# Square sums of the first RMS norm: seven GpSimd additions become four VectorE additions

**Trace summary.** How to read it: one execution, slowest core, us unless ns; L and a number is a source line. 1 busy time by engine, 2 the same in 40 slices (tenths; PEclk the granted TensorE clock), 3 DMA queues, 4 the chain that set the end, 5 groups by cost and what they waited for, 6 DMA issues and landing times.

```text
span 3389.2 us, 44160 instructions
## 1 busy us (share of the span) xinstructions
PE 3354.1 (99%) x17976; PEld 2887.2 (85%) x17976; DVE 2047.5 (60%) x1889; ACT 1618.1 (48%) x1632; POOL 128.7 (4%) x89
## 2 busy tenths in 40 slices
PE   7999999999999999999999999999999999999999
PEld 7998888888888998888888888989989888888887
DVE  5765565556556656656655656567777555555555
ACT  4554544444445464544444445336644544444443
POOL 2120000000000010000000000010020000000000
PEclk9999999999999999999999999999999999999999
DMA  6435555555554435555555554533354455555554
GB/s 244 144 137 182 184 193 186 186 186 189 193 188 177 149 122 188 181 192 189 188 186 186 186 191 158 187 125 137 136 193 157 159 189 186 188 192 189 186 192 167
DMA packets 85990, 600.52 MB, mean 177 GB/s; under 512 B 9392, under 2 KB 11488, under 8 KB 14192
## 3 DMA queue, kind: packets, MB, share of 16 engines
q1 hardware_dynamic: 84128, 591.43, 48.4%
q0 software_dynamic: 1744, 7.34, 0.6%
HBM read 596.64 MB, written 2.10 MB: 177 GB/s over the span
## 4 chain that ended last, share of the span: by engine, by line
PE 95%; DVE 2%; ACT 1%; DMA 1%; POOL 0%; issue 0%; SPq 0%; POOLq 0%; DVEq 0%
PE ps L499 24%; PE ps L501 24%; PE ps L500 24%; PE ps L467 6%; PE ps L468 6%; PE ps L469 6%; PE ps L508 2%; DVE w_lo L1657 1%; DMA w_raw<-in_weights 1%; PE ps L591 0%; PE ps L580 0%; PE ps L662 0%; POOL square_sums L385 0%; ACT scores_h L1157 0%; PE ps L550 0%; DVE scores_h L1749 0%
## 5 line engine op out<-in xcount | busy, mean ns | idle before, releaser
L1136 ACT ACTIVATE w_hi<-w_raw 128x2048 fp32r<-128x2048 f32 x558 | 1067.0, 1914 | 1145.0 <-DMA w_raw<-in_weights 1144.9
L1657 DVE TENSOR_TENSOR w_lo<-w_raw,w_hi 128x2048 fp32r<-128x2048 f32 x558 | 1281.1, 2300 | 497.2 <-ACT w_hi L1136 496.3
L499 PE MATMUL ps<-w_hi,actb_hi 128*128 128x512 f32 x1920 | 749.4, 390 | 0.0
L501 PE MATMUL ps<-w_lo,actb_hi 128*128 128x512 f32 x1920 | 747.1, 389 | 0.0
L500 PE MATMUL ps<-w_hi,actb_lo 128*128 128x512 f32 x1920 | 747.1, 389 | 0.0
L467 PE MATMUL ps<-act_hi,w_hi 128*128 128x256 f32 x1728 | 502.9, 291 | 14.2 <-DVE act_lo L1674 9.1
L468 PE MATMUL ps<-act_lo,w_hi 128*128 128x256 f32 x1728 | 492.5, 285 | 0.0
L469 PE MATMUL ps<-act_hi,w_lo 128*128 128x256 f32 x1728 | 492.3, 285 | 0.0
L499 PE MATMUL ps<-w_hi,h_hi 128*128 128x512 f32 x1216 | 476.4, 392 | 0.0
L501 PE MATMUL ps<-w_lo,h_hi 128*128 128x512 f32 x1216 | 473.4, 389 | 0.0
L500 PE MATMUL ps<-w_hi,h_lo 128*128 128x512 f32 x1216 | 473.3, 389 | 0.0
(11 more groups left out here) (327 smaller groups left out, 2730.2 us busy)
## 6 DMA issues: line engine op xcount, KB each, us to landing
w_raw<-in_weights SPq DMA_DIRECT2D x558, 1024.0 KB, 4.8
w_raw<-in_weights SPq DMA_DIRECT2D x4, 512.0 KB, 8.2
x_features<-in_xT SPq DMA_DIRECT2D x4, 512.0 KB, 8.5
x_stream<-in_x POOLq DMA_DIRECT2D x1, 2048.0 KB, 11.0
mem_sb<-in_mem POOLq DMA_DIRECT2D x4, 512.0 KB, 4.8
out_x<-x_stream SPq DMA_DIRECT2D x4, 512.0 KB, 2.8
w_s_sb<-in_w_s POOLq DMA_DIRECT2D x2, 512.0 KB, 7.6
consts_sb<-in_consts POOLq DMA_DIRECT2D x1, 686.5 KB, 8.5
```

The costliest lines, as they stand in the source:

```text
L499: mm(o, a_hi, hi, start=first and c == 0, stop=False)
L501: end = mm(o, a_hi, lo, start=False, stop=last and c == 3)
L1136: A(w_hi[:, s], w_raw[:, s], ACT.Identity).then_inc(hi_done, 1)
L1657: tt(w_lo[:, s], w_raw[:, s], hi_of(w_hi[:, s]), ALU.subtract).then_inc(w_ready, 1)
```

**Starting point.**

- median of 3 runs: 3391.1 us (3389.21 to 3391.74)
- profiled execution: time, span: 3391.03 us, 3389.2 us
- granted TensorE clock, mean: 0.996
- TensorE matmul busy: 3354.1 us, 99%
- VectorE busy: 2047.5 us, 60%
- ScalarE busy: 1618.1 us, 48%
- GpSimd busy: 128.7 us, 4%

**Task.**

```python
def rms_norm(x, g):
    xf = x.astype(jnp.float32)
    y = xf * lax.rsqrt(jnp.mean(xf * xf, axis=-1, keepdims=True) + EPS)
    return (y * g.astype(jnp.float32)).astype(x.dtype)

def first_block(x, norm1_g, w_in, ...):
    for l in range(DEPTH):                      # DEPTH = 2
        h = rms_norm(x, norm1_g[l])
        q, k, v, gu, gv = jnp.split(h @ w_in[l], splits, axis=-1)
...
        x = x + mixed @ w_o[l]
        x = x + conv_gated_ffn(rms_norm(x, norm2_g[l]), w_up[l], conv_w[l], conv_b[l], w_down[l])
    return x
```

**Change tried.** The seven GpSimd additions of 128 x 512 are gone. VectorE, behind the w_lo of piece 1 and ahead of the w_lo of piece 2, adds the four parts of the squares into the first one (three additions of 128 x 1024, each waiting for the one before) and then folds that to 128 x 512 in a fourth addition. The semaphore `x_summed` now counts 1 here instead of 7, so all later counts on it shift by 6.

```diff
@@ gpsimd
-            for i in range(7):
-                pool.wait_ge(first_squares, (i + 1) // 2 + 1)
-                if i:
-                    pool.wait_ge(x_summed, i)
-                G.tensor_tensor(sqa[:], sqa[:] if i else sq_x[:, 0:2], sq_x[:, 2 * i + 2:2 * i + 4],
-                                ALU.add).then_inc(x_summed, 1)
             pool.wait_ge(acc_free, 4 + 2)
             pool.dma_start(xs[:], x.rearrange("(b p) d -> p b d", p=P)).then_inc(x_tokens_in, 16)
             for l in range(LAYERS):
-                W0, N0, SQ0, SU0 = l * IN1, l * NORMS + 1, l * SQUARED, l * SUMMED + 7
+                W0, N0, SQ0, SU0 = l * IN1, l * NORMS + 1, l * SQUARED, l * SUMMED + 1
...
@@ vector
             dve.wait_ge(hi_done, 2)
             tt(w_lo[:, 1, half:], w_raw[:, 1, half:], hi_of(w_hi[:, 1, half:]), ALU.subtract).then_inc(w_ready, 1)
+            for j in range(1, 4):
+                dve.wait_ge(first_squares, j + 1)
+                step(tt(sq_x[:, 0:4], sq_x[:, 0:4], sq_x[:, 4 * j:4 * j + 4], ALU.add))
+            tt(sqa[:], sq_x[:, 0:2], sq_x[:, 2:4], ALU.add).then_inc(x_summed, 1)
             for l in range(LAYERS):
```

More of the change, by code:

```diff
@@ L418, in _ @@
                     add_squares(SQ0 + 4, SU0 + 3, i, proj[:, U1 + 2 * i:U1 + 2 * i + 2], N0 + 3)
-            N0, SQ0, SU0 = LAYERS * NORMS + 1, LAYERS * SQUARED, LAYERS * SUMMED + 7
+            N0, SQ0, SU0 = LAYERS * NORMS + 1, LAYERS * SQUARED, LAYERS * SUMMED + 1
             pool.wait_ge(added, S_OUT2 - 4)
@@ L598, in _ @@
             for l in range(LAYERS):
-                P0, N0, S0, A0, SU0 = l * LAYER_PIECES, l * NORMS + 1, l * 2, l * PREPS, l * SUMMED + 7
+                P0, N0, S0, A0, SU0 = l * LAYER_PIECES, l * NORMS + 1, l * 2, l * PREPS, l * SUMMED + 1
                 W0, D0 = l * IN1, l * LAYER_SUMS + 1
@@ L794, in _ @@
                         x_quarter(j - 1, D2 + j, A0 + 3 * KC + 4 * max(j - 2, 0))
-            N0, S0, A0, B0, SU0 = LAYERS * NORMS + 1, LAYERS * 2, LAYERS * PREPS, LAYERS * 2, LAYERS * SUMMED + 7
+            N0, S0, A0, B0, SU0 = LAYERS * NORMS + 1, LAYERS * 2, LAYERS * PREPS, LAYERS * 2, LAYERS * SUMMED + 1
             def dt_products():
```

**Forecast.** The prediction took TensorE to bound the kernel: 7.4 us of waiting and 2.3 us of half clock gone, 0.7 us more ahead of piece 2, so 9.0 us less, 3382.1 us, range 3379.5 to 3385.0.

**After the run.** Run time stayed within half a per cent, down by 0.27%.

The changed kernel takes 3382.98 us (median of 11 runs, 3381.17 to 3384.2), the kernel before beside it 3391.74 us (11 runs, 3389.21 to 3393.65). The ratio is 0.9973, with a 95% interval of [0.9966, 0.9981]: 8.8 us less. The profiled execution of the changed kernel took 3384.2 us, the longest of its eleven; its span is 3382.4 us, against 3389.2 us before.

The account below looks back on a forecast made before the run.

Parts of the forecast that it names:

- The wait of 7.4 us goes: TensorE's 7.4 us wait for the GpSimd additions disappears, as the sums are there at about 23.4 us, ahead of 31.1.
- The half clock behind that wait goes, worth 2.3 us: Totals and part of piece 3 ran 4.59 us at half clock; at full clock about 2.3 us, so 2.3 us gone.
- An addition of 128x1024 costs what the subtraction of that size does, 1.22 us, and the last one half; the w_lo of piece 2 starts 0.7 us late: On VectorE, 1.22 us per large addition, half for the last; sums at about 23.4 us, w_lo of piece 2 0.7 us late.
- TensorE's wait ahead of piece 2 grows from 1.1 to 1.8 us, and the clock holds: TensorE waits 1.8 instead of 1.1 us for the w_lo of piece 2, costing 0.7 us, without a clock drop.
- the forecast's worst case: The 1.8 us pause halves the clock through pieces 2 and 3 and the totals: about 3 us loss, 3394 us; slower 0.03.
- its milder adverse case: The clock drops behind the pause ahead of piece 2 for only some 4.6 us, costing 2.3 us: 3384.4 us, within 0.2%.
- Nothing later takes it back: After the totals the 9.0 us gain stays: TensorE is 99% busy; factor, copies and x load move earlier with the totals.

**Why the prediction was right, and where two steps of it missed.**

The main cause is shown: TensorE stood still for 7.4 us because seven additions on GpSimd, 24.4 to 38.35 us, were the last thing that the totals of the first norm needed (four matmuls, which add the square sums over the partitions), and TensorE, which takes its queue in order, was through with all that stood ahead of the totals at about 31.1 us. With the additions on VectorE they are done at 23.54 us, no wait stands ahead of the totals, and the kernel takes 3382.98 instead of 3391.74 us, 8.8 us less (ratio 0.9973, 95% interval [0.9966, 0.9981]). TensorE's matmuls are busy for 99% of the program, so what is saved at its head arrives at the end almost whole. The forecast was 3382.1 us, with a range of 3379.5 to 3385.0. (Weights come in pieces of 1 MB, counted from 0, and TensorE needs the w_lo of each, the rounding remainder that VectorE makes; piece 2 stands just ahead of the totals and piece 3 just behind.)

Point by point:

- *The wait of 7.4 us goes.* Right. That it hangs on the moment of the sums is shown by moving that moment in three ways. With the same seven GpSimd additions only started earlier, the sums were ready at 34.02 us, the wait was 3.2 us and the kernel took 3388.04 us. With four larger additions on GpSimd, 37.47 us, 6.4 us and 3391.38 us. With seven small ones on VectorE, 23.69 us, no wait, and 3385.53 and 3385.21 us in two series (the kernel before took 3391.69 us beside the first three of these times and 3392.06 us beside the last). So the gain needs neither larger instructions nor a VectorE undisturbed by GpSimd: in the run with the early start the w_lo of pieces 2 to 4 took 8.89 us, exactly as before, and the wait still fell by 4.2 us.
- *The half clock behind that wait goes, worth 2.3 us.* Right: the four totals took 1.02 us instead of 2.04, and the stretch with totals and piece 3 has a granted clock of 1.00 instead of 0.51 at its start. From the first of the totals to the copy of piece 3 it was 6.81 us instead of 8.98, so 2.2 us came back. The forecast took half of the time at half clock; the matmuls of a piece stood 0.21 us apart there and 0.12 us at full clock, a little less than twice.
- *An addition of 128x1024 costs what the subtraction of that size does, 1.22 us, and the last one half; the w_lo of piece 2 starts 0.7 us late.* Right: 3.74 us for three and 0.69 us for the last. The w_lo starts at 23.46 instead of 22.71 us, and piece 2 at 25.80 instead of 25.06.
- *TensorE's wait ahead of piece 2 grows from 1.1 to 1.8 us, and the clock holds.* This step missed in the traced execution. The wait was 2.27 us there, because TensorE was also through with piece 1 about 0.4 us sooner, and the clock then was 0.50 for 3.10 us of piece 2. From the start of its first matmul to that of its last, piece 2 took 7.11 us instead of 5.74: 1.4 us lost. It ended within piece 2, not after piece 3 as in the forecast's worst case (3394 us). The forecast had named such a drop as its milder adverse case, with 2.3 us, and not counted on it. In a second trace of the same kernel the pause was 2.20 us and the clock stayed at 1.00. So this term differs from execution to execution.
- *Nothing later takes it back.* This step missed by 0.8 us. By the copies of finished pieces, whose starts follow TensorE, the changed kernel was 7.62 us ahead of the one before up to about 92 us in the first trace and 6.80 us ahead at 130 us; in the second trace it was 9.27 and 8.45 us. In between VectorE stood behind GpSimd, and TensorE then waited for a w_lo (the last section). In the first trace it was 6.8 us at the end (span 3382.4 against 3389.2 us).

The sum of the forecast is 7.4 + 2.3 - 0.7 = 9.0 us. With the 2.2 us that came back, and the 0.8 us given back later, it is 8.1 us, and with the drop in piece 2 it is 6.7 us, close to the 6.8 us of the first trace, which was the slowest of its eleven executions. The measured median of 8.8 us lies above both. That it came within 0.3 us of the forecast is in part luck: two losses of 0.8 and 1.4 us were not in the sum, and single executions of the changed kernel spread over 3 us.

What stays open: four additions were 1.5 us faster than seven where both ran on one chip, with overlapping intervals. In the traces of the two series piece 2 starts 0.15 and 0.56 us later with seven, and in every run some 0.4 us more of the time lies outside the span (2.2 against 1.8 us); the rest has no cause shown. And splitting the four around the w_lo of piece 2 brought the pause down to 1.0 us but no shorter median (3383.27 us). How often the clock falls behind a pause of two to three microseconds was not counted over runs. The mean granted clock of the changed kernel's runs, 0.998 in the two fastest and 0.996 in the three slowest of eleven, shows that the clock differs from run to run, but not where.

On the engines themselves the Trainium skill, "GPSIMD Engine Reference", section "4.1 Engine selection", says that elementwise work with two inputs belongs on VectorE, as GpSimd is about twice as slow at it. This trace agrees: 128x512 took 1.26 us on GpSimd where nothing disturbed it and 0.69 us on VectorE, 1.8 times. But the factor alone does not make the gain. Of the 14.8 us by which the sums came earlier, 5.3 us are the earlier start (19.07 instead of 24.41 us) and 9.5 us the shorter chain (4.47 instead of 13.94 us). GpSimd started late because it stood in its queue until 24.4 us behind a wait for weights and three DMA issues, while the squares' first part was ready at 18.0 us; and its chain was three times as long, not 1.8 times, mostly because the first three of its additions lay beside VectorE's w_lo and took up to 3.16 instead of 1.26 us.

**What to carry to other kernels.**

Look in the list of the bounding engine's waits for the ones that end on a slow helper engine, and find out when that helper could have started as against when its queue let it: here an in-order wait for unrelated weights held the chain up by 6.4 us, and with the additions put ahead of it the result came 4.3 us earlier. Price the move by the moment at which the result is ready against the moment at which it is needed; sums ready at 27.1 us instead of 23.54, with two of the four additions moved back, gave the same time within 0.3 us, and both are ahead of the need (that run also had a shorter pause ahead of piece 2, so it does not isolate the moment). Count a wait of the matmul engine with the half clock that may follow it (7.4 us of waiting took 2.2 us more), and ask of any pause that the move lengthens whether it will bring one too.

**What the runs showed of the hardware.**

Pauses of nearly the same length were followed by either clock. TensorE's windows behind the pause ahead of piece 2, first of the second run of the changed kernel (pause 2.20 us):

```profile
25.52:28.60 3.08, 3.08 (x25) 1.00 1.03 406
```

then with seven additions on VectorE, first run (pause 2.71 us):

```profile
25.95:29.05 3.10, 3.10 (x26) 1.00 1.05 431
```

and its second run (pause 2.71 us again):

```profile
26.08:29.18 3.10, 3.10 (x15) 0.55 1.01 404
```

The first trace of the changed kernel had 0.50 behind 2.27 us. So of four such pauses two were followed by half clock. Behind pauses of 1.0 and 1.1 us it stayed at 1.00 (the kernel with two of the four additions moved behind the w_lo of piece 2, and the kernel before).

GpSimd can hold up for microseconds a VectorE instruction that has little to do. Two rows of VectorE and the one of GpSimd in the timeline of the changed kernel:

```profile
97.61 1.25 DVE L1662 SCALAR_TENSOR_TENSOR query_factors<-query_factors 128x16 f32<-128x16 f32 x1
98.89 4.52 DVE L1827 TENSOR_SCALAR query_factors<-query_factors 128x16 f32<-128x16 f32 x1
...
97.56 5.82 POOL L395 TENSOR_TENSOR sqk<-arena,cos_gains 128x512 f32<-128x512 f32 x2 [56.57 <-PE ps L627]
```

The same two rows in the kernel before, where GpSimd's pair began a moment later:

```profile
105.22 0.17 DVE L1668 SCALAR_TENSOR_TENSOR query_factors<-query_factors 128x16 f32<-128x16 f32 x1
105.43 0.17 DVE L1829 TENSOR_SCALAR query_factors<-query_factors 128x16 f32<-128x16 f32 x1
...
105.56 5.87 POOL L401 TENSOR_TENSOR sqk<-arena,cos_gains 128x512 f32<-128x512 f32 x2 [58.08 <-PE ps L633]
```

Sixteen columns took 0.17 us when they were ahead of GpSimd's pair, and 4.52 us, until it was done at 103.4 us, when they were behind its start. The Trainium skill, "SBUF — State Buffer", section "Who interferes with whom", says that the pair of ports which VectorE and GpSimd share is an exclusive lock, and of VectorE instructions that use both of VectorE's port pairs that whoever issues first gets the shared pair for its whole instruction, while the other blocks. The times agree with that: the 1.25 us row ends at 98.86 us and the first of GpSimd's two instructions at 98.83, the 4.52 us row at 103.41 us and the second at 103.37.

Who came first went with TensorE's clock. GpSimd's pair waits for two matmuls of 512 columns, in the kernel before and then in the changed one:

```profile
103.89 1.51 PE L633 MATMUL ps<-sqk,consts_sb 128*128 128x512 f32 x2
...
96.27 1.13 PE L627 MATMUL ps<-sqk,consts_sb 128*128 128x512 f32 x2
```

The second of them took 1.00 us before, at a granted clock of 0.53, and 0.62 us in the changed kernel, at 0.85; so GpSimd's pair was released that much later before, and VectorE was already through. In the trace with two additions moved behind the w_lo of piece 2 it took 1.06 us, and VectorE came first there too. In the other six of the eight traces of this kernel and its variants, two of the changed kernel among them, it took 0.59 to 0.62 us, and GpSimd came first. In these six TensorE waited 0.6 to 0.7 us for a w_lo some 17 us later, here in the first trace of the changed kernel:

```profile
114.41 0.39 PE L461 MATMUL ps<-act_hi,w_hi 128*128 128x256 f32 x1 [0.61 <-DVE w_lo L1651]
```

TensorE's lead over the kernel before fell by 0.8 us in each of the six, and with the two additions moved it did not fall (9.46 and 9.45 us).
